# The expert stage of a hybrid layer: row gathers replaced by two dense products with a gate matrix

**Profile.** How to read it: one execution, slowest core, us unless ns; L and a number is a source line. 1 busy time by engine, 2 the same in 40 slices (tenths; PEclk the granted TensorE clock), 3 DMA queues, 4 the chain that set the end, 5 groups by cost and what they waited for, 6 DMA issues and landing times.

```text
span 2038.9 us, 10518 instructions
## 1 busy us (share of the span) xinstructions
PE 507.2 (25%) x2224; PEld 407.5 (20%) x2224; DVE 1713.5 (84%) x2082; ACT 180.9 (9%) x353; POOL 1518.8 (74%) x1132
## 2 busy tenths in 40 slices
PE   6888979982001100200011002000200000001000
PEld 4367868872001100200011002000200000001000
DVE  8878988778888888788888987888888888989888
ACT  2025540030000000000000000000000000000000
POOL 4201423349898989798989897989897989898995
PEclk8999989986555655555556555555555555555555
DMA  9988878979989898989799988798988899898998
GB/s 391 420 333 343 343 300 361 421 291 367 359 322 355 344 367 292 378 314 362 290 352 355 374 314 346 279 363 311 367 320 347 323 344 361 341 376 320 403 361 332
DMA packets 98846, 705.50 MB, mean 346 GB/s; under 512 B 11104, under 2 KB 11360, under 8 KB 14432
## 3 DMA queue, kind: packets, MB, share of 16 engines
q0 software_dynamic: 73728, 536.90, 68.6%
q1 hardware_dynamic: 25056, 167.97, 20.4%
HBM read 702.74 MB, written 2.10 MB: 346 GB/s over the span
## 4 chain that ended last, share of the span: by engine, by line
POOL 60%; issue 16%; DVE 11%; DMA 7%; PE 4%; POOLq 1%; ACT 0%; DVEq 0%; SPq 0%; ACTq 0%
POOL small L455 27%; POOL mixer L457 25%; POOL ada_ring L457 7%; DMA ada_ring<-in_w_ada 6%; DVE ada_ring L937 5%; PE bank L485 3%; DVE peer L1263 2%; DMA w_ring<-in_w_chunks 1%; POOLq L453 1%; DMA mixer<-in_peer_v,small 0%; POOLq L454 0%; DVE mixer L1108 0%; PE bank L475 0%; PE bank L509 0%; PE bank L561 0%
## 5 line engine op out<-in xcount | busy, mean ns | idle before, releaser
L455 POOL TENSOR_TENSOR small<-small 128x1 f32<-128x1 f32 x512 | 609.9, 1191 | 118.5 <-DVE small L1255 105.1
L1263 DVE SCALAR_TENSOR_TENSOR peer<-mixer,small,peer 128x2048 f32<-128x2048 f32 x192 | 456.7, 2379 | 91.3 <-DMA mixer<-in_peer_v,small 78.8
L1255 DVE CUSTOM_DVE_ANT_0 mixer<-mixer,mixedT 128x2048 f32<-128x2048 f32 x192 | 432.1, 2290 | 72.5 <-DMA mixer<-in_peer_u,small 57.4
L457 POOL DMA_INDIRECT mixer<-in_peer_u,small x192 | 353.1, 1839 | 28.7 <-issue 6.9
L662 PE MATMUL bank<-keysT,sqsum 128*128 128x128 f32 (+1 forms) x32 | 8.5, 412 | 1108.7 <-ACT sqsum L872 1108.7
L457 POOL DMA_INDIRECT mixer<-in_peer_v,small x192 | 259.0, 1349 | 28.5 <-issue 5.9
L937 DVE CUSTOM_DVE_ANT_0 ada_ring<-ada_ring,silu_row 128x2048 f32<-128x2048 f32 x96 | 225.8, 2363 | 34.2 <-DMA ada_ring<-in_w_ada 33.1
L662 PEld LDWEIGHTS bank<-keysT,sqsum 128*128 128x128 f32 x32 | 6.8, 289 | 1111.1 <-issue 1111.0
L485 PE MATMUL bank<-h_wide,w_ring 128*128 128x256 f32 (+1 forms) x960 | 221.0, 390 | 3.1 <-DMA w_ring<-in_w_chunks 1.7
L485 PEld LDWEIGHTS bank<-h_wide,w_ring 128*128 128x128 f32 x960 | 186.6, 196 | 33.5 <-issue 2.7
L1263 DVE SCALAR_TENSOR_TENSOR peer<-ada_ring,small,peer 128x2048 f32<-128x2048 f32 x64 | 152.3, 2380 | 31.8 <-DMA ada_ring<-in_peer_v,small 27.7
(11 more groups left out here) (202 smaller groups left out, 822.7 us busy)
## 6 DMA issues: line engine op xcount, KB each, us to landing
ada_ring<-in_w_ada SPq DMA_DIRECT2D x96, 1024.0 KB, 9.6
w_ring<-in_w_chunks SPq DMA_DIRECT2D x46, 1024.0 KB, 9.7
w_ring<-in_w_qkv SPq DMA_DIRECT2D x16, 640.0 KB, 11.3
mixer<-in_peer_u,small POOLq DMA_INDIRECT x192, 8.0
mixer<-in_peer_v,small POOLq DMA_INDIRECT x192, 8.6
x2T<-in_xT SPq DMA_DIRECT2D x1, 2048.0 KB, 7.7
ada_ring<-in_w_chunks SPq DMA_DIRECT2D x2, 1024.0 KB, 13.3
result<-peer SPq DMA_DIRECT2D x8, 256.0 KB, 4.9
```

What stands on the lines that cost most here:

```text
L455: g.tensor_tensor(tick[:, slot:slot + 1], tick[:, ROWS:ROWS + 1], tick[:, ROWS:ROWS + 1], ALU.add).then_inc(s_hold, 1)
L457: g.indirect_dma_start(ring_row(slot), None, table, bass.IndirectOffsetOnAxis(ap=idx[parity][:, c:c + 1], axis=0)).then_inc(s_row[slot], 16)
L1255: v.tensor_tensor_reduce(ring_row(local % ROWS), ring_row(local % ROWS), h2tok[:, t, :], 1.0, 0.0, ALU.mult, ALU.add, dots[:, k:k + 1]).th ...
L1263: v.scalar_tensor_tensor(peer[:, t, :], ring_row(local % ROWS), wgt[:, k:k + 1], peer[:, t, :], ALU.mult, ALU.add).then_inc(s_row_used, 1)
```

**Starting point.**

| what | value |
|---|---|
| time, median of 2 runs | 2036.41 us (2031.88 to 2040.95) |
| span of the profiled execution | 2038.9 us |
| TensorE, matmuls busy | 507.2 us (25%) |
| VectorE busy | 1713.5 us (84%) |
| GpSimd busy | 1518.8 us (74%) |
| ScalarE busy | 180.9 us (9%) |
| moved by DMA | 705.50 MB, 346 GB/s over the span |
| of these, by the gathers | 536.90 MB |

**Computes.**

```python
q = (tf @ w_q).reshape(T, 8, 2, 128)                  # T = 256 tokens
s = einsum('thpd,hpnd->thpn', q, sub_keys)            # 128 keys in each half
sv, si = top_k(s, 16)
cand_s = sv[:, :, 0, :, None] + sv[:, :, 1, None, :]
cand_i = si[:, :, 0, :, None] * 128 + si[:, :, 1, None, :]
top_s, pos = top_k(cand_s, 16)
idx = take_along_axis(cand_i, pos, axis=-1)
g = softmax(top_s)
...
u = u_tab[ic]                                         # (chunk, 8, 16, 2048)
act = gelu(einsum('cd,chkd->chk', xc, u))
w = gc * act
return einsum('chk,chkd->cd', w, v_tab[ic])
```

**Change tried.** The expert stage computes all 16,384 experts for all 256 tokens. An expert number is 128 * row + column; a tile is the 128 experts of one row number. The steps:

- The query product of all 16 half heads runs first, in one go, and all eight heads' key scores are kept.
- For each of the 128 tiles of `peer_u` (transposed by the host into the layout of a weight chunk), TensorE multiplies it with all tokens (16 products, 128x256), and ScalarE writes the GELU into a tile of `experts_w`, which holds 128 x 256 values in each of 128 partitions.
- Meanwhile VectorE makes the selection for both groups of tokens, all heads. The exact picks and their softmax weights are turned by TensorE so that tokens lie along the free axis. For each token, VectorE writes two one-hot matrices (128 picks x 128 columns, and 128 picks x 128 rows times the gate), and TensorE multiplies them to the token's 128 x 128 gate matrix. Four tokens make one batch; the 64 batches follow tiles 62 to 125.
- `experts_w` is multiplied by the gates: for tiles that are already there by batch (`gate_out`), for later ones by tile (`join`).
- For each of the 128 tiles of `peer_v`, TensorE multiplies 16 blocks of 128x128 with the tile of `experts_w`, 16 outputs of 128x256 being summed in the eight banks over all tiles. VectorE adds the result, times g2, to x.
- The last 16 pieces of `w_ada` (g2) move from the output projection to the time of the selection. The output is written transposed.

```diff
-            with pool.Fori(0, PH // 2) as i:
-                for local in range(PAIR_ROWS):
...
-                    g.indirect_dma_start(ring_row(slot), None, table,
-                                         bass.IndirectOffsetOnAxis(ap=idx[parity][:, c:c + 1], axis=0)
-                                         ).then_inc(s_row[slot], 16)
...
+            for n in range(2 * NT):
+                slot = tile_slot(n)
+                if n >= TSLOTS:
+                    sp.wait_ge(s_tile_used, n - TSLOTS + 1)
...
+                sp.dma_start(w_ring[:, slot, :], peer_uT[n] if n < NT else peer_v[(n - NT) * P:(n - NT + 1) * P, :]
+                             ).then_inc(s_tile[slot], 16)
...
+            def gate_batch(b):
+
+                pe.wait_ge(s_hot, b + 1)
+                if b >= 2:
+                    pe.wait_ge(s_gtev, b - 1)
+                for n in range(TB):
+                    last = mm(bank[GATE_BANKS[b % 2]][:, n * P:(n + 1) * P], hot2[b % 2][:, n, :],
+                              hot1[b % 2][:, n, :], start=True, stop=True)
+                last.then_inc(s_gtps, 1)
...
+            for n in range(1, KC):
+                query_chunk(n)
+                if n == 3:
+                    pe.wait_ge(s_keys, 16)
+                if n % 2 and n >= 5:
+                    head_score((n - 5) // 2)
...
+            for j in range(NT):
+                wait_tile(j)
+                if j >= 2:
+                    pe.wait_ge(s_gelu, j - 1)
+                slot = tile_slot(j)
+                part_of_chunk(bank[j % 2], w_ring[:, slot, :], hT, range(KC), start=True, stop=True
+                              ).then_inc(s_tile_used, 1)
+                if j in MAP_AFTER:
+                    expert_map(MAP_AFTER.index(j))
+                if 0 <= j - G_FROM < NB:
+                    gate_batch(j - G_FROM)
...
+            def expert_out(j, c):
+                return mm(bank[c // 2][:, c % 2 * TOK:(c % 2 + 1) * TOK], w_ring[:, tile_slot(NT + j), c * P:(c + 1) * P],
+                          experts_w[:, j, :], start=(j == 0 and c % 2 == 0), stop=(j == NT - 1),
+                          skip_group_check=True)
+
+            for j in range(NT - TAIL):
+                wait_tile(NT + j)
+                if j:
+                    pe.wait_ge(s_joined, j + 1)
+                for c in (range(KC) if j else [*range(4, KC), *range(4)]):
...
+                    last = expert_out(j, c)
+                last.then_inc(s_tile_used, 1)
...
-            def experts(i, parity, t):
...
-                    v.tensor_tensor_reduce(ring_row(local % ROWS), ring_row(local % ROWS), h2tok[:, t, :], 1.0, 0.0,
-                                           ALU.mult, ALU.add, dots[:, k:k + 1]).then_inc(s_row_used, 1)
...
-                    v.scalar_tensor_tensor(peer[:, t, :], ring_row(local % ROWS), wgt[:, k:k + 1], peer[:, t, :],
-                                           ALU.mult, ALU.add).then_inc(s_row_used, 1)
...
+            def gate_hot(b):
+
+                for n in range(TB):
+                    at_ = b * TB + n
+                    own.mark(v.tensor_scalar(hot2[b % 2][:, n, :], iota_row[:, :], col_of[:, at_:at_ + 1], None,
+                                             ALU.is_equal))
+                    last = v.tensor_scalar(hot1[b % 2][:, n, :], iota_row[:, :], row_of[:, at_:at_ + 1],
+                                           gate_of[:, at_:at_ + 1], ALU.is_equal, ALU.mult)
...
+            def join(j):
+
+                n = TB * gates_before(j)
+                dve.wait_ge(s_gelu, j + 1)
+                if n:
+                    dve.wait_ge(s_gtev, gates_before(j))
+                    v.tensor_tensor(experts_w[:, j, 0:n], experts_w[:, j, 0:n], gelu_part[j % 2][:, 0:n], ALU.mult
+                                    ).then_inc(s_joined, 1)
+
+            def gate_out(b):
+
+                ends, tok = G_FROM + b + 1, slice(b * TB, (b + 1) * TB)
+                src = bank[GATE_BANKS[b % 2]][:, :].rearrange("p (t j) -> p j t", t=TB)
+                dve.wait_ge(s_gtps, b + 1)
+                own.mark(v.tensor_tensor(experts_w[:, 0:ends, tok], experts_w[:, 0:ends, tok], src[:, 0:ends, :],
+                                         ALU.mult))
+                v.tensor_copy(experts_w[:, ends:NT, tok], src[:, ends:NT, :]).then_inc(s_gtev, 1)
+                own.settle()
```

More of the change, by code:

```diff
@@ L39 @@
 WSLOTS = 4
+TSLOTS = 5
 ASLOTS = 4
-ROWS = 8
-PAIR_ROWS = 2 * TT * 2 * TOPK
+NT = NKEY
+TB = 4
+NB = TOK // TB
+G_FROM = 62
+TAIL = 4
+ROUND = 1.5 * 2.0 ** 23
 COLS = {}
@@ L94, in unit_heads, with tile_slot, gates_before, build @@
     return t, heads, P * (t + 1)
+def tile_slot(n):
+    return (n + TSLOTS - 1) % TSLOTS
+def gates_before(j):
+    return min(max(j - G_FROM, 0), NB)
 MIX_ORDER = list(range(LC, 2 * LC)) + list(range(LC))
+QUERY_BANKS = (4, 5, 6, 3)
+SCORE_BANKS = (2, 7)
+GATE_BANKS = (2, 3)
+MAP_BANK = 4
+EXP_AFTER = (34, 58)
+MAP_AFTER = (46, 60)
+LATE_ADA = (0, 1, 1, 1, 1, 1, 1, 1, 2, 1, 1, 1, 2, 1, 1, 0)
 UNITS = 6
 FIRST_UNIT_CHUNK = 2
-def build(nc, xT, cols, rowv, pos, w_ada, w_qkv, w_chunks, gates, keys, peer_u, peer_v, out):
+def build(nc, xT, cols, rowv, pos, w_ada, w_qkv, w_chunks, gates, keys, peer_uT, peer_v, out):
     with ExitStack() as ctx:
@@ L167, in build @@
         lru_sum, attn_sum = rinv, sqsum
-        qpT = [sqsum, lru_sq]
         x2_squares = probs[0]
         last_sq = probsT[0][:, 0:2 * TOK]
+        keysT = mixer[:, 0:2048].rearrange("p (c n) -> p c n", c=2 * PH)
+        qpT = [mixer[:, 2048 + i * TOK:2048 + (i + 1) * TOK] for i in range(4)]
+        head_scores = mixer[:, 5120:9216].rearrange("p (h s) -> p h s", h=PH)
+        gelu_part = [sb(f"gelu_part{i}", [P, TOK]) for i in range(2)]
+        row_of, col_of, gate_of = lru_sq, rinv, sqsum
+        hot1 = [sb(f"hot1_{i}", [P, TB, P]) for i in range(2)]
+        hot2 = [sb(f"hot2_{i}", [P, TB, P]) for i in range(2)]
         at = [0]
@@ L197, in build @@
         lam_t = [little(LC) for _ in range(4)]
[L198 to L209, removed]
+        query_shift = little(4)
+        tk = [9216]
         def topk_part(n, dt=F32):
             tk[0] += n
-            assert tk[0] <= D
-            v = picks[:, tk[0] - n:tk[0]]
+            assert tk[0] <= 6 * D
+            v = mixer[:, tk[0] - n:tk[0]]
             return v if dt == F32 else v.bitcast(dt)
[L217 to L226, removed]
+        top_v = topk_part(2 * TOPK).rearrange("p (a k) -> p a k", a=2)
+        top_i = topk_part(2 * TOPK, U32).rearrange("p (a k) -> p a k", a=2)
+        top_f = topk_part(2 * TOPK).rearrange("p (a k) -> p a k", a=2)
+        cand_s = topk_part(NCAND)
+        cand_i = topk_part(NCAND)
+        best_v = topk_part(TOPK)
+        best_p = topk_part(TOPK, U32)
+        best_f = topk_part(TOPK)
         hot = topk_part(TOPK * NCAND).rearrange("p (k c) -> p k c", k=TOPK)
-        gate2 = picks[:, :]
+        chosen = [topk_part(PH * TOPK) for _ in range(TT)]
+        gates_tok = [topk_part(PH * TOPK) for _ in range(TT)]
+        gate_sum = topk_part(PH)
         bank = [ctx.enter_context(nc.psum_tensor(f"bank{i}", [P, 512], F32)) for i in range(8)]
@@ L278, in build @@
         s_x2, s_x2sq, s_x2add, s_shift2 = sem("s_x2"), sem("s_x2sq"), sem("s_x2add"), sem("s_shift2")
[L280 to L292, removed]
+        s_qev, s_sps, s_scev = sem("s_qev"), sem("s_sps"), sem("s_scev")
+        s_h2scaled = sem("s_h2scaled")
+        s_bests, s_bexp, s_gates = sem("s_bests"), sem("s_bexp"), sem("s_gates")
+        s_mapps, s_hot, s_gtps, s_gtev = sem("s_mapps"), sem("s_hot"), sem("s_gtps"), sem("s_gtev")
+        s_tile = [sem(f"s_tile{i}") for i in range(TSLOTS)]
+        s_tile_used = sem("s_tile_used")
+        s_gelu, s_joined = sem("s_gelu"), sem("s_joined")
+        s_acc, s_fin, s_out = sem("s_acc"), sem("s_fin"), sem("s_out")
         def col(name, k=None):
@@ L337, in _ @@
             sp.dma_start(gate_w, gates.rearrange("p (g c n) -> p g c n", g=2, c=LC)).then_inc(s_gatew, 16)
-            with sp.Fori(0, 4) as i:
+            with sp.Fori(0, 2) as i:
                 for j in range(16):
@@ L349, in _ @@
                                  ).then_inc(s_ada[j % ASLOTS], 16)
[L351 to L372, removed]
@@ L374, in _ @@
-            sp.wait_ge(s_out, 16 * TT * 4)
+            with sp.Fori(0, 2) as i:
+                for j in range(8):
+                    sp.wait_ge(s_w_used, 2 * KC + i * 8 + j - WSLOTS + 1)
+                    sp.dma_start(w_ring[:, j % WSLOTS, :], piece(w_chunks, KC + i * 8 + j)
+                                 ).then_inc(s_w[j % WSLOTS], 16)
+                    sp.wait_ge(s_ada_used, 4 * KC + i * 8 + j - ASLOTS + 1)
+                    sp.dma_start(ada_ring[:, j % ASLOTS, :], piece(w_ada, 4 * KC + i * 8 + j)
+                                 ).then_inc(s_ada[j % ASLOTS], 16)
@@ new lines, in _ @@
+            for n in range(KC):
+                sp.wait_ge(s_w_used, 3 * KC + n - WSLOTS + 1)
```

(246 more changed lines are left out.)

178 lines of the change are left out of this document (47 added, 131 removed).

**Estimate beforehand.** It took VectorE and its gathers as the bound from about 430 us, and moved the path to TensorE: 530 us, plus 893, 70, 893 and 12 us, gave 2400 us, 18% slower, range 2365 to 2460.

**After the run.** The edit cost 15.7% of the run time.

The kernel after takes 2359.95 us (median of 2 runs, 2359.71 to 2360.20) against 2036.41 us: 1.157 times the time of before, with a 95% interval of 1.152 to 1.162. It is 16% slower.

The account below looks back on a forecast made before the run.

Parts of the forecast that it names:

- queries and key scores end: Before the dense passes: queries start at 411.87 us, 16 chunks take 112 us, key scores 10 us, ending about 530 us.
- 128 tiles of `peer_u`, 64 gate batches: First dense pass on TensorE: tiles add 893 us, gate batches 70 us, reaching 1493 us.
- 128 tiles of `peer_v`: Second dense pass on TensorE: adds another 893 us, reaching 2386 us.
- last additions, write, joints: End of the kernel and small waits at the joints: some 12 us, reaching 2400 us.
- TensorE becomes the bound and the kernel gets slower by much more than 2%: Whole kernel: the path moves from VectorE and gathers to TensorE, 18% slower; chance of slower 97%.
- The rest hides: Beside the dense passes: tile moves at 150 GB/s, VectorE's selections by about 950 us, its batch work of 3 to 4 us.
- a granted clock below full over 1.9 ms: TensorE's long run: a clock somewhat below full was one reason for the upper side of the range, to 2460 us.
- a chunk of 16 products that takes 5.4 us: Rival in TensorE's long float32 run: 5.4 instead of 6.98 us, ending near 1995 us; chance of faster 1%, within 2% 2%.
- A chunk, sized at 6.98 us: Unit of queries and both passes: 16 products of 128x256, from two back to back in 13.95 us.
- A gate batch, sized at 1.1 us: Within the `peer_u` pass: eight records each, where 0.61 us bought four; 64 batches make 70 us.
- The end and the joints, sized at 12 us: Last additions, the write and small waits at the joints, together some 12 us, giving 2400 us.

**Why the forecast was right in direction and 40 us too long.**

**The main cause of the slower time.** The kernel after is bound by TensorE's float32 products, from the queries to the end. Each of the 256 tiles (128 of `peer_u`, 128 of `peer_v`) costs 16 products of 128x256, 6.91 us from start to start, 1769 us in all, plus 57 us for 64 gate batches. Before, the stage from about 429 us to the end at 2038.9 took 1610 us, of which 1187 us were VectorE's 512 operations on gathered rows. In after the queries are done at 528.27 us, and the two dense passes alone take from there to 2354.15 us, 1826 us. Removing the gathers gave back all that VectorE and GpSimd spent on them; the dense arithmetic costs more than that. The span grew by 319 us: the two passes are 216 us longer than that whole stage of before, 99 us are queries and key scores that now stand ahead of the passes (429 to 528.27 us), and 4 us are the end. In before TensorE made nearly all of these queries beneath the row work, being busy for only 136 of the 1610 us. Three runs show that it is the products and nothing beside them. With half of the products of the `peer_v` pass left out and all bytes moved, the time fell by 438 us, about 128 times half of 6.91 us, to 1922.11 us, below before. With half the bytes of nearly all tiles and all products kept, it stayed, 2361.07 us. With the `peer_v` products in bf16 it fell to 1802.67 us.

Which engine set the pace of the stage before is not settled, as no run changed that kernel. Its page puts 60% of the chain that ended last on GpSimd and 11% on VectorE:

```profile
POOL 60%; issue 16%; DVE 11%; DMA 7%; PE 4%; POOLq 1%; ACT 0%; DVEq 0%; SPq 0%; ACTq 0%
```

In the 1610 us GpSimd was busy for 1395 and VectorE for 1363. What the change took away is the stage as a whole, whichever of the two bound it.

**What the forecast said, step by step** (times on the span of the profiled execution):

| step | forecast | trace of after | difference |
|---|---|---|---|
| queries and key scores end | 530 | 528.3 | -1.7 |
| 128 tiles of `peer_u`, 64 gate batches | 893 + 70 = 963 | 941.7 (528.27 to 1469.94) | -21.3 |
| 128 tiles of `peer_v` | 893 | 884.2 | -8.8 |
| last additions, write, joints | 12 | 3.7 (2354.15 to 2357.9) | -8.3 |
| sum | 2398, given as 2400 | 2357.9 | -40 |

- *TensorE becomes the bound and the kernel gets slower by much more than 2%.* Right, as above.
- *The rest hides.* Right. DMA at 135 to 186 GB/s is far from its limit, and could have given more: with half of the `peer_v` products left out it gave 304 GB/s, with one wait of 1.5 us in the pass. VectorE's share of a gate batch is done long before the next: in the stretch with batches it is busy 175 of 507 us. The doubled gate products cost their full 56.5 us, which they would not if VectorE set the pace.
- *What could make it longer: a granted clock below full over 1.9 ms.* It did not come: 1.00 in each of three stretches that cover 528 to 2354 us but for 13 us.
- *What could make it no slower: a chunk of 16 products that takes 5.4 us.* It did not come: 6.91 us.

**The step that failed is the sizes of three terms**, all read too high, and their sum was larger than the 35 us between the forecast and the lower end of its range.

1. *A chunk, sized at 6.98 us, costs 6.91.* 256 of them make 17 to 18 us. The forecast took it from two chunks that began after a wait of 0.69 us: between the start of the first and the start of what followed them lay 13.95 us, where the same 64 records in an unbroken run take 451.32 - 437.51 = 13.81 us in after. In before the first record stood 442.93 - 442.61 = 0.32 us ahead of the second, not 0.216 (the two rows below). Such a start is paid once for a wait, not once for a chunk; multiplied by 256 it is a large error. It explains 0.10 of the 0.14 us; the rest stays open, as does the reason for the slow start.

```profile
442.61 0.48 PE L485 MATMUL bank<-h_wide,w_ring 128*128 128x256 f32 x1 [0.69 <-ACT mixedT L886]
...
442.93 0.59 PE L485 MATMUL bank<-h_wide,w_ring 128*128 128x256 f32 x2
```

2. *A gate batch, sized at 1.1 us, costs 0.89.* 64 of them make 13 us. It was taken from the duration of a group of four records, 0.61 us, and doubled, with a little cut off. That duration has one drain in it, the 0.16 us by which a record is shown beyond the start of the next, so four records add 0.45 us. With every gate product made twice the kernel took 2416.48 us, 56.5 us more for 64 batches.
3. *The end and the joints, sized at 12 us, cost 3.7.* The turn from one pass to the other has no gap at all (the first record of the `peer_v` pass starts at 1469.94 us without any wait in its row). The kernel makes first those outputs that go to other banks; that the gap is missing because of this order is argued, no run changed it. At the end all outputs but the last two are already added and on their way when TensorE stops.

The range was too narrow on this side: it allowed for dear surprises only (a clock, a late batch), and not for terms read from rows with a start or a drain in them.

**What to carry to other kernels.**

Price a sparse stage made dense by the engine that will carry it: here 4096 products at 432 ns, against 512 row operations of 2.3 to 2.4 us and their waits. At float32 the dense way loses by 16%; a kernel that may multiply one of the two passes in bf16 has the opposite sign, 1802.67 (one run) against 2032.37 us, and is then bound by DMA in that pass.

When one row is to be multiplied by hundreds, read it from start to start within an unbroken run. A group's duration has a drain in it, a group after a wait has a slow start in it, and a mean of overlapping records has both.

Before a change trades traffic for arithmetic, ask which of them has slack: halving the bytes here bought nothing.

**What the runs showed of the hardware.**

- TensorE held its full granted clock for 1.8 ms of unbroken float32 products (1.00 in all stretches) and lost no time beside them: idle 0.0 us before 4096 records, every one shown with 378 to 380 ns in the stretch from 1500 to 2300 us.
- Traffic beside a TensorE that is fully busy had no price: 216 ns for a record at 150 GB/s and at 304 GB/s, and the same time of the kernel (2359.95 and 2361.07 us) with 150 and with 77 GB/s in that pass.
- A record's duration fits the Trainium skill, "TensorE: Matmul & The Clock Gate", section "Single matmul latency", which gives (398 + N) / 2.4 ns for a single bf16 product at full clock. That is 272.5 ns at N = 256, where the bf16 records have 275 ns, and 379 ns at N = 512, where the float32 records of 256 columns, counted as 512, have 379 ns. Of this only N / 2.4 and a little more is paid in a run of records: 113 ns against 106.7 in bf16, 216 against 213.3 in float32.
- With bf16 operands read as every second 2-byte element, TensorE still took one record per product at 0.113 us for 256 columns.
